# One product of 512 columns for the high and low weights of the dense sections with token rows

**Profile.** The page is one execution under the profiler, slowest core; times in us unless marked ns, Lnnn a source line. Parts: engine busy times, 40 slices in busy tenths (PEclk is TensorE's granted clock), DMA queues, the critical chain, the costliest instruction groups (busy, mean ns, idle before and its releaser), DMA issues.

```text
span 794.7 us, 14395 instructions
## 1 busy us (share of the span) xinstructions
PE 709.3 (89%) x5450; PEld 567.7 (71%) x5450; DVE 393.2 (49%) x870; ACT 294.5 (37%) x530; POOL 140.9 (18%) x247
## 2 busy tenths in 40 slices
PE   1999999999999999999799999985999999687880
PEld 1799999999666689999688899874565554343430
DVE  3575433466755553848677577647622222111123
ACT  5433554375633354656433445434211111101010
POOL 6000100000443400042342110000112322121110
PEclk9999999999999999999999999996999999999995
DMA  5243443321888934372898659937899999999975
GB/s 202 107 149 118 149 156 122 131 103 72 283 245 252 273 131 166 107 244 100 267 351 291 213 190 383 374 110 267 345 421 420 419 419 421 418 419 421 420 311 208
DMA packets 38185, 202.57 MB, mean 255 GB/s; under 512 B 7442, under 2 KB 7970, under 8 KB 18914
## 3 DMA queue, kind: packets, MB, share of 16 engines
q1 hardware_dynamic: 23938, 158.98, 51.8%
q0 software_dynamic: 13744, 41.32, 16.4%
q10 hardware_dynamic: 432, 1.31, 0.4%
HBM read 184.24 MB, written 23.12 MB: 261 GB/s over the span
## 4 chain that ended last, share of the span: by engine, by line
PE 63%; DMA 18%; DVE 11%; ACT 4%; issue 3%; SPq 0%; POOL 0%; DVEq 0%; ACTq 0%; POOLq 0%
PE bank L1871 23%; DMA fm<-in_w_moe 11%; PE bank L1875 10%; PE bank L2243 7%; PE bank L1861 4%; DMA em<-in_w_moe 4%; PE bank L2263 3%; PE bank L2033 2%; DVE rm L1201 2%; ACT rm L860 1%; PE bank L2215 1%; DMA out_C_sample<-fm 1%; DMA fm<-y_rows 1%; PE bank L2127 1%; PE bank L2022 1%
## 5 line engine op out<-in xcount | busy, mean ns | idle before, releaser
L1871 PE MATMUL bank<-rm 128*128 128x320 f32 x1344 | 205.7, 311 | 0.0
L1871 PEld LDWEIGHTS bank<-rm 128*128 128x128 f32 x1344 | 197.4, 188 | 4.4 <-issue 3.9
L1201 DVE TENSOR_TENSOR rm<-fm,rm 128x2048 fp32r<-128x2048 f32 x48 | 110.2, 2295 | 64.9 <-ACT rm L860 64.3
L1875 PE MATMUL bank<-rm 128*128 128x256 f32 x960 | 122.2, 286 | 0.0
L1875 PEld LDWEIGHTS bank<-rm 128*128 128x128 f32 x960 | 118.5, 194 | 1.2 <-DVE fm L1600 0.5
L2243 PE MATMUL bank<-fm,em 128*64 128x256 f32 x368 | 90.9, 392 | 16.6 <-DMA fm<-in_w_moe 11.3
L860 ACT ACTIVATE rm<-fm 128x2048 fp32r<-128x2048 f32 x48 | 92.1, 1919 | 16.5 <-PE bank L1871 10.2
L2243 PEld LDWEIGHTS bank<-fm,em 128*64 128x64 f32 x368 | 48.5, 139 | 51.7 <-issue 29.6
L2245 PE MATMUL bank<-fm,em 128*64 128x256 f32 x320 | 79.7, 394 | 0.0
L1159 ACT ACTIVATE fm<-bank 64x256 f32<-64x256 f32 x32 | 12.0, 375 | 137.7 <-PE bank L2245 137.7
L792 POOL DMA_INDIRECT y_rows<-fm,im x32 | 28.9, 903 | 166.7 <-DVE fm L1767 166.7
(11 more groups left out here) (411 smaller groups left out, 942.0 us busy)
## 6 DMA issues: line engine op xcount, KB each, us to landing
fm<-in_w_moe SPq DMA_DIRECT2D x57, 1024.0 KB
fm<-in_w_dense SPq DMA_DIRECT2D x48, 1024.0 KB, 4.9
em<-in_w_moe SPq DMA_DIRECT2D x39, 1024.0 KB
fm<-in_state_C POOLq DMA_DIRECT2D x32, 257.0 KB, 5.7
out_C_sample<-fm POOLq DMA_DIRECT2D x32, 257.0 KB, 7.0
fm<-in_cache_kT POOLq DMA_DIRECT2D x16, 512.0 KB, 7.1
fm<-in_cache_v POOLq DMA_DIRECT2D x8, 512.0 KB, 5.1
em<-in_cache_v POOLq DMA_DIRECT2D x8, 512.0 KB, 7.5
```

The source lines that it names most:

```text
L1201: s(TT(pair[c % 2][1], cube(raw[c % RAW1], KC), pair[c % 2][0], ALU.subtract), sem("split_done"))
L1871: ins = mm(bank[b][:, 0:NT], w[:, k, P * u:P * (u + 1)], a[:, k, :], start=first, stop=final)
L1875: ins = mm(bank[b][0:r, 0:CW], a[:, k, TILE0[u]:TILE0[u] + r], w[:, k, :], start=first, stop=final)
```

**Starting point.**

| what | value |
| --- | --- |
| time, median of 3 runs | 799.26 us (797.43 to 800.2) |
| span of the profiled execution | 794.7 us |
| TensorE busy | 709.3 us (89%) |
| VectorE busy | 393.2 us (49%) |
| ScalarE busy | 294.5 us (37%) |
| L1875, products of prompt units in token sections | 960, 122.2 us |
| L1861, products of sample units | 320, 42.8 us |
| share of the chain that ended last: L1875, L1861 | 10.1%, 4.0% |
| share of the chain: weights of the experts (DMA) | 14% |

**Computes.**

```python
h = rmsnorm(x, norm1_g)
proj = h @ w_in
mq, mk, mv, mo, mi, mf, fq, fk, fv, ff, ga, gb = jnp.split(proj, bounds, axis=-1)
h_a, C, n, m = mlstm_sequence(q_a, k_a, v_a, ig, lf_a, C0, n0, m0)
h_a = sigmoid(mo) * rmsnorm(h_a, mlstm_norm_g)
branch_a = h_a @ w_branch_mlstm
q_b, k_b = rmsnorm(fq, q_norm_g), rmsnorm(fk, k_norm_g)          # 8 heads of 128
o_b = fox_attention(q_b, k_all, v_all, F_all[:, past_len:], F_all, past_len)
branch_b = o_b @ w_branch_fox
x = x + (sigmoid(ga) * branch_a + sigmoid(gb) * branch_b) @ w_out
x = x + hierarchical_moe(rmsnorm(x, norm2_g), ...)               # 32 experts, two for each token
return x, k_b, v_b, lf_b, C, n, m
```

**Patch.** For each step of the contraction, `hi` and `lo` are read as one moving operand of 512 columns, and the product with `x_hi` (or with the sample rows) fills both halves of a bank; the product `hi*x_lo` of a prompt unit is added into the first half. ScalarE copies the second half of a prompt unit to its place, and VectorE adds the first half to it; for the sample unit VectorE adds the second half and then the first. In `out`, VectorE adds each half to the residual rows. The bank of a prompt unit is free after VectorE's addition (`low_added`), and what waited for ScalarE's copy waits for that addition. The diff, without a few waits that are renamed in the same way:

```diff
@@ -159,6 +159,7 @@
 
 
 THIRD = [u == 2 for c in range(NCH) for u in range(units_of(c))]
+BY_TOKEN = [u < 2 and SECTIONS[c // CPS] in ("mv", "fk", "fq", "fv") for c in range(NCH) for u in range(units_of(c))]
 
 
 class Steps:
...
@@ -444,6 +445,14 @@
         def thirds(n):
 
             return sum(THIRD[:n])
+
+        def added(n):
+
+            return sum(BY_TOKEN[:n]) + thirds(n)
+
+        def n_added(c):
+
+            return added(sum(units_of(k) for k in range(c)))
 
         def first(section):
 
...
@@ -876,7 +885,7 @@
 
                     act.wait_ge(sem("unit_full"), n0 + i + 1)
                     if n_low(c):
-                        act.wait_ge(sem("low_added"), n_low(c))
+                        act.wait_ge(sem("low_added"), n_added(c))
                     s(A_(low[0:NS, :], bank[b][NS:2 * NS, 0:CW], ACT.Copy), sem("low_taken"))
                     return
                 if sec in ("bm", "bf", "out"):
...
@@ -892,7 +901,7 @@
                         ins = A_({"mo": sgm, "ga": sga, "gb": sgb}[sec][:, j, :], src, ACT.Sigmoid)
                 else:
                     r = ROWS[u]
-                    src = bank[b][0:r, 0:CW]
+                    src = bank[b][0:r, CW:2 * CW]
                     if sec == "mv":
                         ins = A_(vx(u, cc, DM), src, ACT.Copy)
                     else:
...
@@ -1578,7 +1589,12 @@
                     dve.wait_ge(sem("low_taken"), n_low(c) + 1)
                     dst = vx(u, cc, DM) if sec == "mv" else \
                         {"fk": fk, "fq": fq, "fv": fv}[sec][0:NS, u, CW * cc:CW * (cc + 1)]
+                    s(TT(low[0:NS, :], bank[b][0:NS, CW:2 * CW], low[0:NS, :], ALU.add))
                     s(TT(dst, bank[b][0:NS, 0:CW], low[0:NS, :], ALU.add), sem("low_added"))
+                if sec in ("mv", "fk", "fq", "fv") and u < 2:
+                    dve.wait_ge(sem("unit_free_a"), n0 + u + 1 - n_low(c))
+                    dst = vx(u, cc, DM) if sec == "mv" else {"fk": fk, "fq": fq, "fv": fv}[sec][:, u, CW * cc:CW * (cc + 1)]
+                    s(TT(dst, bank[b][:, 0:CW], dst, ALU.add), sem("low_added"))
                 if sec not in ("bm", "bf", "out"):
                     return
                 dve.wait_ge(sem("unit_full"), n0 + i + 1)
...
@@ -1597,6 +1613,7 @@
                     if u == 2:
                         dve.wait_ge(sem("low_taken"), n_low(c) + 1)
                         s(TT(xr[0:r, u, w], low[0:r, :], xr[0:r, u, w], ALU.add), sem("low_added"))
+                    s(TT(xr[0:r, u, w], bank[b][0:r, CW:2 * CW], xr[0:r, u, w], ALU.add))
                     s(TT(x1[0:r, u, w], bank[b][0:r, 0:CW], xr[0:r, u, w], ALU.add),
                       sem("x1_full" if (c, i) == (NCH - 1, 2) else "unit_free_v"))
                     s(TT(h2[0:r, u, w], x1[0:r, u, w], g2row[0:r, w], ALU.mult), sem("h2_full"))
...
@@ -1838,6 +1855,7 @@
                 if at == 0:
                     pe.wait_ge(sem("split_done"), c + 1)
                 hi, lo = pair[c % 2]
+                both = rm[:, 4096 * (c % 2):4096 * (c % 2) + 2 * UN].rearrange("p (s k w) -> p k s w", s=2, k=KC)
                 x = r1 if sec not in ("bm", "out") else r2
                 if u == 0 and c == 0:
                     pe.wait_ge(sem("xT_free"), 6)
...
@@ -1847,8 +1865,8 @@
                 m = n0 + at - NRING
                 if m >= n_act:
                     pe.wait_ge(sem("unit_free_v"), m - n_act + 1)
-                elif m >= 0 and THIRD[m]:
-                    pe.wait_ge(sem("low_added"), thirds(m + 1))
+                elif m >= 0 and (THIRD[m] or BY_TOKEN[m]):
+                    pe.wait_ge(sem("low_added"), added(m + 1))
                 elif m >= 0:
                     pe.wait_ge(sem("unit_free_a"), m + 1 - thirds(m))
                 b = (n0 + at) % NRING
...
@@ -1857,23 +1875,22 @@
 
                         for s in ("samp_hi", "samp_lo"):
                             pe.wait_ge(sem(s), 1 if sec != "out" else 2 + k)
-                        for i, w in enumerate((hi, lo)):
-                            ins = mm(bank[b][:, 0:CW], samp[:, k, :], w[:, k, :], start=(k == 0 and i == 0),
-                                     stop=(k == KC - 1 and i == 1))
+                        ins = mm(cube(bank[b][:, 0:2 * CW], 2), samp[:, k, :], both[:, k], start=(k == 0), stop=(k == KC - 1))
                         continue
                     if u == 0 and sec == "out" and cc == 0:
                         pe.wait_ge(sem("m_split"), k + 1)
                     if u == 0 and sec == "bf" and cc == 0:
                         pe.wait_ge(sem("o_split"), k + 1)
-                    for i, (w, a) in enumerate(((hi, x[0]), (hi, x[1]), (lo, x[0]))):
-                        first, final = k == 0 and i == 0, k == KC - 1 and i == 2
-                        if sec in BY_FEATURE:
+                    if sec in BY_FEATURE:
+                        for i, (w, a) in enumerate(((hi, x[0]), (hi, x[1]), (lo, x[0]))):
                             ins = mm(bank[b][:, 0:NT], w[:, k, P * u:P * (u + 1)], a[:, k, :],
-                                     start=first, stop=final)
-                        else:
-                            r = ROWS[u]
-                            ins = mm(bank[b][0:r, 0:CW], a[:, k, TILE0[u]:TILE0[u] + r], w[:, k, :],
-                                     start=first, stop=final)
+                                     start=(k == 0 and i == 0), stop=(k == KC - 1 and i == 2))
+                        continue
+                    r, w = ROWS[u], slice(TILE0[u], TILE0[u] + ROWS[u])
+                    mm(cube(bank[b][0:r, 0:2 * CW], 2), x[0][:, k, w], both[:, k], start=(k == 0), stop=False,
+                       skip_group_check=True)
+                    ins = mm(bank[b][0:r, 0:CW], x[1][:, k, w], hi[:, k, :], start=False, stop=(k == KC - 1),
+                             skip_group_check=True)
                 if ks[-1] == KC - 1:
                     ins.then_inc(sem("unit_full"), 1)
 
...
@@ -1980,7 +1997,7 @@
                 claim(st, 4)
                 if c == 0:
 
-                    pe.wait_ge(sem("unit_free_a"), units(first("mv") + h + 1)[0] - n_low(first("mv") + h + 1))
+                    pe.wait_ge(sem("low_added"), added(units(first("mv") + h + 1)[0]))
                 full(mm(bank[4][:, 0:DE], SW[n % 2], vx(c, h), start=True, stop=True), 4)
                 pe.wait_ge(sem("kw_ready"), n + 1)
                 for k, b in enumerate((6, 7)):
```

More of the change, by code:

```diff
@@ L749, in _ @@
                 if p == 1:
-                    pool.wait_ge(sem("unit_free_a"), units(first("bm"))[0] - n_low(first("bm")))
-                    pool.wait_ge(sem("low_added"), n_low(first("bm")))
+                    pool.wait_ge(sem("low_added"), added(units(first("bm"))[0]))
+                    pool.wait_ge(sem("low_added"), n_added(first("bm")))
                     out(O["v_prompt"], fv[:, 0:2, :], "v_stored")
@@ L1001, in SA @@
                 pe_past(("P2", 1, HM - 2 + h) if h < 2 else ("SB", h - 2, BS - 1))
-                act.wait_ge(sem("low_added"), n_low(first("mv") + h + 1))
+                act.wait_ge(sem("low_added"), n_added(first("mv") + h + 1))
                 s(A_(vx2[NS:2 * NS, h, :], vx2[0:NS, h, :], ACT.Copy))
@@ L1031, in N1 @@
                 if t == 2:
-                    act.wait_ge(sem("low_added"), n_low(first(("fk", "fq")[w]) + CPS))
+                    act.wait_ge(sem("low_added"), n_added(first(("fk", "fq")[w]) + CPS))
+                else:
+                    act.wait_ge(sem("low_added"), added(units(first(("fk", "fq")[w]) + CPS)[0]))
                 s(A_(sqt[0:r, :], src[0:r, t, :], ACT.Square), sem("squared"))
@@ L2119, in FS3 @@
                     if p == 0 and j == 2:
-                        pe.wait_ge(sem("unit_free_a"), units(first("fv") + CPS)[0] - n_low(first("fv") + CPS))
-                        pe.wait_ge(sem("low_added"), n_low(first("fv") + CPS))
+                        pe.wait_ge(sem("low_added"), added(units(first("fv") + CPS)[0]))
+                        pe.wait_ge(sem("low_added"), n_added(first("fv") + CPS))
                     for h in range(HF // 2):
```

**Estimate beforehand.** The prediction took TensorE to bound the kernel in the dense sections with token rows. Its terms, -6.0 + 4 + 1 = -1.0 us, gave no change that counts: 798.3 us, between 793.0 and 804.5.

**Effect.** New time over old: 1.0082, so slower.

The changed kernel takes 803.41 us (median; 800.77 to 805.05) beside 797.43 us for the kernel before (794.73 to 800.2). The ratio is 1.0082, 95% interval 1.0051 to 1.0114: slower by 6.0 us (4 to 9 us by the interval).

A forecast was written before the change was run, and what follows sets the result against it.

The forecast's parts named there:

- all three terms of the sum: Whole kernel: -6.0 us for merged products, +4 us for the norm stretches, about +1 us for the output section.
- Two products of 256 columns into one of 512 save 12 to 13 ns, 6.0 us over 480 pairs: Dense sections with token rows: 320 pairs in prompt tiles and 160 in the sample tile merge, saving about 6.0 us.
- The norm stretches cost 4 us in all: Around the norms of keys and queries: added VectorE additions make TensorE wait 2 us in each of two stretches.
- The output section costs about 1 us: Output section: transposes wait for VectorE, each wait grows by 0.42 us, about 1 us in all.
- Elsewhere the three banks hide the additions, and the expert stage only shifts: Where VectorE is half idle, three banks hide its additions; the expert stage behind only shifts.
- The slow side: Norm stretches: VectorE's queue holds up TensorE by 5 us each, kernel 804 us; chance of slower 0.30.

**Why the prediction was wrong.**

The change made the kernel 0.8% slower, 803.4 us where 797.4 us were measured before. The main cause is the additions that it gives VectorE in two places where TensorE already depends on VectorE: around the norms of keys and queries, and in the output section. With the same 512-column products but without the new additions, the kernel was 4.4 us faster than before; with additions it is 6.5 us slower by the ratio, so they cost about 11 us, uncertain by 3, together with the later release of the banks. With the old products and no additions for the prompt units of the four chunks beside the norms and for the whole output section, and the change everywhere else, it was 2.0 us faster than before (0.9975, 0.9961 to 0.9990).

The measured time lies inside the range that was given, 793.0 to 804.5 us, but no change that counts was forecast, and all three terms of the sum missed on the same side. Point by point (a norm stretch is the time from the sample unit of the last `fk` chunk to that of the third `fq` chunk, and the second one the same from `fq` to `fv`):

- **Two products of 256 columns into one of 512 save 12 to 13 ns, 6.0 us over 480 pairs.** The sign was right, the size was not. The forecast took a fixed 12 ns for each product from the difference between 256 and 320 columns, and put 512 at 227 ns. It took 230 ns in sample units, 10 ns less than two of 256, and a step of a prompt unit went from 0.3595 to 0.352 us, 7.5 ns less. That makes 4.0 us (7.68 to 7.48 us a chunk, 20 chunks), and 4.4 us (2.8 to 5.9) when the products were run alone. The Trainium skill, "TensorE: Matmul & The Clock Gate", section Back-to-back issue gap, gives an isolated gap of N / 2.4 + 2.5 ns, by which a pair would save 2.5 ns, an estimate, and about 131 ns for each product of 512 columns in a long stream; the trace has 230 ns, and the measured 10 ns decides here.
- **The norm stretches cost 4 us in all.** This is the step that failed most: TensorE's wait for VectorE was named, but sized too small. The forecast priced one bank, that of a sample unit, with 1.3 us to spare against three to five additions of 0.42 us; that alone gives 0 to 0.8 us. Units waiting behind a norm were named without a price, and the 2 us a stretch were not worked out from rows. The waits were 8.1 us in the two stretches, 1.1 us before, and the stretches grew from 26.6 and 27.1 to 29.6 and 30.0 us. The bank that hurt was that of a prompt unit. ScalarE had emptied it by 320.22 us, and in the kernel before such a copy freed the bank; now its addition stood behind the rest of a norm piece and ran at 322.48 us, and TensorE stood for 2.79 us. The Trainium skill, "PSUM — Partial Sum Buffer", section Engine vs sequencer instructions, says that the queues of ScalarE, VectorE and GpSimdE are strict FIFO; the trace agrees: the addition was ready 2.3 us before it ran. When only the prompt units of the four chunks beside the norms were put back, the stretches took 26.3 and 26.8 us, and the time was 1.0022 of before.
- **That was not the order alone.** When the same additions were moved into the middle of the norm pieces, the waits for banks shrank from 8.1 to 0.4 us, but TensorE waited 4.7 us for the normed rows instead, ran one unit at a lower granted clock behind such a wait (3.5 us instead of 2.0), and the time stayed (1.0078). The stretches took 29.1 us each, and about 1.5 us of the first are the lower clock, so the order has a share, but most of the loss stayed. VectorE's sequence from the split to the last norm piece is 19.05 us long in the kernel before (318.68 to 337.73) and 20.87 us in the changed one (315.31 to 336.18), with pauses of 0.4 us only. Not every addition in it costs: with the prompt units put back, one more addition for the sample unit was still in the sequence, 19.50 us long, and the stretch was as short as with the products alone. The runs show room for one addition there and not for four.
- **The output section costs about 1 us.** The waits there were right in kind and too small in number: the forecast added 0.42 us to each wait, but the additions of all units that stand ahead in VectorE's order add up before the row that TensorE waits for. TensorE's longest wait for such a row, of 1.69 us, became 2.94 us, all waits went from 3.8 to 6.9 us, and the section from 43.6 to 46.6 us. Of the 3.1 us, 1.9 us are waits for these rows (2.1 to 4.0) and 1.2 us waits for ScalarE (0.3 to 1.5), which were 1.5 us with the products alone too. With that section alone put back, it took 43.7 us and the kernel 1.0055 of before, not clear of the noise beside 1.0082. With the norm chunks already put back, the section brought the ratio from 1.0022 to 0.9975, 3.7 us, uncertain by 2, at a granted clock of 1.00 over the section in both.
- **Elsewhere the three banks hide the additions, and the expert stage only shifts.** This held as far as it was measured. With both places put back, additions remained in the other chunks and the kernel was faster than before. What follows the output section took 259.1 us before and 260.6 us after, but also 261.0 us in that faster kernel, so nothing shows that the change lengthens it.
- **The sum.** Forecast: -6.0 + 4 + 1 = -1.0 us. Measured by the rows: -4.0 us for the products, +7.0 us for the norm stretches (8.1 less 1.1), +3.1 us for the output section, +6.1 us in all; the medians differ by 6.0 us. That the two agree so closely is luck: the interval is 4 to 9 us, and the spans of the two profiled executions differ by 7.2 us. The slow side was named, VectorE's queue holding up TensorE around the norms, and given the smallest chance, 0.30; its 804 us stood on -6, +10 and +1 us, so that it came so near to 803.4 us is luck as well: the wait grew by 3.5 us a stretch rather than the 5 us named there, the products gained less, and the output section lost more.

Left open: how much would be won by taking work off VectorE's sequence around the norms with all additions kept. The attempt, the sums of squares on ScalarE, made VectorE wait 2.9 us for ScalarE and shortened its sequence by 0.95 us only. Open too is how much the order of VectorE's work costs by itself, without the lower clock.

**What to carry to other kernels.**

A product that is merged on TensorE and added up on another engine moves its cost to that engine, and its bank is free only when that engine's sequence gets there. Before such a change, find the stretches in which the emptying engine works without a break and TensorE waits for its results; there an addition can cost more than its own time, and elsewhere it may be free. Here VectorE's sequence beside a norm became 1.8 us longer and the stretch 3.0 us. The change can then be made only where the emptying engine has pauses: in this kernel that turned 0.8% slower into 0.25% faster.

**What was not expected of the hardware.**

- Squares with a running sum are dear on ScalarE when they are small. With the norms' sums of squares moved to ScalarE, each square of 128 columns took 0.31 us with 0.19 us for reading the sum, 0.43 us from one to the next, so that eight took 3.45 us where one square of 1024 columns took 1.06 us.
- The length of a wait did not tell TensorE's clock behind it. In the kernel with VectorE's additions moved into the middle of the norm pieces, TensorE worked through a unit at full speed up to 326 us, waited 2.04 us, and then ran at a granted clock of 0.65 over 4.2 us, in part at the lower level of 1.2 GHz; in the changed kernel it waited 2.79 us from 320.26 us and went on at the full clock of 2.4 GHz (granted 1.00). The windows (from and to, length, busy us and counts of the engines, granted clock, DMA share, GB/s), first with the additions moved and then the changed kernel:

```profile
326.00:328.20 2.20, 0.23 (x2) 0.00 (x0) 2.17 (x2) 2.10 (x5) 0.00 (x0) 1.00 0.00 0
328.20:332.40 4.20, 4.12 (x16) 3.44 (x17) 4.06 (x5) 1.38 (x3) 0.00 (x0) 0.65 0.14 31
```

```profile
320.20:323.00 2.80, 0.06 (x1) 0.00 (x0) 2.66 (x5) 1.07 (x2) 0.00 (x0) 1.00 0.54 228
323.00:326.00 3.00, 2.95 (x17) 2.61 (x18) 2.49 (x5) 1.02 (x3) 0.00 (x0) 1.00 0.00 0
```
